# Query and key norm and rope for two token tiles at a time, without the cast, sums taken one step ahead

## The chip, the cores and the metric
The kernel runs on all 8 cores of one Trainium2 chip. Each core handles 2 of the 16 sequences, with no exchange between cores. The metric is the device time of the slowest core in microseconds (us).

## The reference
One layer of a bidirectional encoder on x of 16 x 2048 tokens x 1024 features. What matters here is the attention branch:

```python
h = _rmsnorm(x, g_mix[l]); proj = h @ w_in[l]
q_a, k_a, v_a, cx, cb, cc, q_m, gate_logits = jnp.split(proj, IN_SPLITS, axis=-1)
q_a = _partial_rope(_rmsnorm(q_a.reshape(b, s, 12, 64), g_qn_attn[l]), cos, sin)
k_a = _partial_rope(_rmsnorm(k_a.reshape(b, s, 12, 64), g_kn_attn[l]), cos, sin)
# rmsnorm(t, g) = t * rsqrt(mean(t*t, -1) + eps) * g, over the 64 values of a head
# partial rope on the first 16 of 64: t1, t2 = t[..., :8], t[..., 8:16]
#   [t1*cos - t2*sin, t2*cos + t1*sin], the other 48 pass through
for gi, (window, dilation) in enumerate(((128, 1), (512, 4), (2048, 16))):
    o_g, lse_g = _dilated_attention(q_a[:, :, gi], k_a[:, :, gi], v_a[:, :, gi], window, dilation)
```

Each of the 3 groups has 4 heads of 64. The branch is joined with a gated convolution and a cross-attention by gates and an output projection; then comes a mixture of 32 experts. None of these parts is touched by the change.

## The kernel before, in words
The five engines have one program each and meet in barriers between stages. For each of the core's 2 sequences (b) the stages are: row norm, attention, memory and convolution, merge, output projection; after both come routing and the experts.

The attention stage runs over 3 groups g. In each group there are 16 token tiles of 128 tokens. A tile n is one projection of 8 matmuls to the 4 query and 4 key heads of the group (512 columns) into one of four PSUM banks, PF[n % 4]. Tiles go in pairs pr = 0 to 7. I call this part of a group the pair loop; after it come the value projections, the scores and the weighted sums, which the change doesn't touch. For a pair the order of the engines' programs is this:

- TensorE (PE), in `attention` of `tensor_program`: the 16 matmuls of pair pr, then `qk_transposes(pr - 1)`: 8 transposes of the pair before from qkb to PSUM bank PB[n % 2]. A tile's transposes wait for the semaphore s_qrot (rope written) and for the copy out of PB of tile n - 2 (s_qkT). A projection waits until its bank has been read by the norm's multiply of tile n - 4 (s_qkn).
- ScalarE (ACT), in `attention` of `scalar_program`: squares of the two tiles (sqb), two square roots on the sums, two casts of the normed tiles to bf16 (qkn to qkb), then `qkT_write(pr - 1)`: four copies of the transposed tiles from PB to qkT.
- VectorE (DVE), in `attention` of `vector_program`: two sums of squares (L987), two reciprocals (L990), two multiplies of the 512 PSUM values by the head's factor (L996), two gains on the first 16 values of each head (L1000), eight rope products of 64 values (L1011), and four rope sums of 64 values (L1017 and L1018), which overwrite the first 16 values of each head in qkb after the cast.

All these waits are in the engine's own program order: an engine that waits does nothing of what is behind.

GpSimd (POOL) issues weight loads. At the end of the attention stage it waits for the last value projection (s_vmm), issues eight loads for the next stage and only then goes into the barrier.

Of the kernel before, what the change touches and what calls it, by code (L numbers as in the profile page):

```python
# [27 lines left out]
KB = 1024  # L28
# [70 lines left out]
def build_nc():  # L99
# [79 lines left out]
    den = ar.alloc("den", [64, SEQ // 2], F32)  # L179
    sqb = [ar.alloc("sqb%d" % i, [128, 512], F32) for i in range(2)]  # L180
    qkn = [ar.alloc("qkn%d" % i, [128, 8, 64], F32) for i in range(2)]
    qkb = [ar.alloc("qkb%d" % i, [128, 8, 64], BF16) for i in range(4)]
    rp = [ar.alloc("rp%d" % i, [128, 4, 8, 8], F32) for i in range(4)]
    s8 = [ar.alloc("s8%d" % i, [128, 8], F32) for i in range(2)]
    PT = [ar.alloc("PT%d" % i, [128, 2, 256], BF16) for i in range(4)]
# [126 lines left out]
    s_qrt, s_qrc, s_qkn = sem("qk_sqrt"), sem("qk_recip"), sem("qk_normed")  # L312
    s_qg, s_qkb, s_qrp = sem("qk_gained"), sem("qk_cast"), sem("qk_roped_parts")
    s_qrot, s_qtr, s_qkT = sem("qk_rotated"), sem("qk_transposed"), sem("qkT_written")
# [60 lines left out]
    def tensor_program(e):  # L375
# [13 lines left out]
        def attention(b):  # L389
            for g in range(3):  # L390
# [6 lines left out]
                def qk_transposes(pr):  # L397
                    for i in (2 * pr, 2 * pr + 1):
                        n = bg * 16 + i
                        e.wait_ge(s_qrot, 2 * (n + 1))  # L400
                        if n >= 2:
                            e.wait_ge(s_qkT, 2 * (n - 1))
                        qf = qkb[n % 4][:].rearrange("p h d -> p (h d)")
                        for j in range(4):
                            ins = e.transpose(out=PB[n % 2][:, j, :], in_=qf[:, j * 128:(j + 1) * 128], identity=ident[:])
                        ins.then_inc(s_qtr, 1)
# [3 lines left out]
                for pr in range(8):  # L410
                    for i in (2 * pr, 2 * pr + 1):
                        n = bg * 16 + i
                        st = 128 * (i % nt) * dil + i // nt
                        sel = slice(st, st + 127 * dil + 1, dil)
                        if n >= 4:
                            e.wait_ge(s_qkn, n - 3)
                        proj(PF[n % 4][:], lambda k: hT[:, k, sel], lambda k: wqkv[g % 2][:, k, 0:512], 8).then_inc(s_qmm, 1)
                    if pr >= 1:
                        qk_transposes(pr - 1)
# [31 lines left out]

                e.wait_ge(s_qkn, 16 * (bg + 1))
                e.wait_ge(s_qkT, 32 * (bg + 1))
# [251 lines left out]
    def scalar_program(e):  # L705
# [9 lines left out]
        def attention(b):  # L715
            for g in range(3):
                bg = b * 3 + g

                def qkT_write(pr):
                    for i in (2 * pr, 2 * pr + 1):  # L720
# [5 lines left out]
                                     scale=gcol[:, 1:2]).then_inc(s_qkT, 1)  # L726

                for pr in range(8):
                    n0 = bg * 16 + 2 * pr
                    for p in range(2):  # L730
                        n = n0 + p
                        e.wait_ge(s_qmm, n + 1)
                        if n >= 2:
                            e.wait_ge(s_qss, n - 1)
                        e.activation(out=sqb[p][:], in_=PF[n % 4][:], func=AF.Square).then_inc(s_qsq, 1)
                    for p in range(2):
                        n = n0 + p
                        e.wait_ge(s_qss, n + 1)
                        e.activation(out=s8[p][:], in_=s8[p][:], func=AF.Sqrt, scale=1.0 / 64, bias=eps_c[:, 0:1]).then_inc(s_qrt, 1)
                    for p in range(2):  # L740
                        n = n0 + p
                        e.wait_ge(s_qg, n + 1)
                        if n >= 4:
                            e.wait_ge(s_qtr, n - 3)
                        e.activation(out=qkb[n % 4][:], in_=qkn[p][:], func=AF.Copy).then_inc(s_qkb, 1)
                    if pr >= 1:
                        qkT_write(pr - 1)
# [191 lines left out]
    def vector_program(e):  # L939
# [38 lines left out]
        def attention(b):  # L978
            for g in range(3):
                dil = DIL[g]  # L980
                nt = SEQ // dil // 128
                bg = b * 3 + g
                for pr in range(8):
                    n0 = bg * 16 + 2 * pr
                    for p in range(2):
                        e.wait_ge(s_qsq, n0 + p + 1)
                        e.tensor_reduce(out=s8[p][:], in_=sqb[p][:].rearrange("p (h d) -> p h d", h=8), axis=AX.X, op=ALU.add).then_inc(s_qss, 1)  # L987
                    for p in range(2):
                        e.wait_ge(s_qrt, n0 + p + 1)
                        e.reciprocal(out=s8[p][:], in_=s8[p][:]).then_inc(s_qrc, 1)  # L990
                    for p in range(2):
                        n = n0 + p
                        e.wait_ge(s_qrc, n + 1)
                        if n >= 2:
                            e.wait_ge(s_qkb, n - 1)
                        e.tensor_tensor(out=qkn[p][:], in0=PF[n % 4][:].rearrange("p (h d) -> p h d", h=8),  # L996
                                        in1=s8[p][:].unsqueeze(2).to_broadcast([128, 8, 64]), op=ALU.mult).then_inc(s_qkn, 1)
                    for p in range(2):
                        e.wait_ge(s_qkn, n0 + p + 1)
                        e.tensor_tensor(out=qkn[p][:, :, 0:16], in0=qkn[p][:, :, 0:16], in1=gqkB[:, :, 0:16], op=ALU.mult).then_inc(s_qg, 1)  # L1000
                    for p in range(2):
                        n = n0 + p
                        ti = g * 16 + 2 * pr + p
                        cB = cosT[:, ti, :].unsqueeze(1).to_broadcast([128, 8, 8])
                        sB = sinT[:, ti, :].unsqueeze(1).to_broadcast([128, 8, 8])
                        t1, t2 = qkn[p][:, :, 0:8], qkn[p][:, :, 8:16]
                        e.wait_ge(s_qg, n + 1)
                        if g == 0 and pr == 0:
                            e.wait_ge(s_sin, 2 * b + 2)
                        for q, (a, w) in enumerate(((t1, cB), (t2, sB), (t2, cB), (t1, sB))):  # L1010
                            e.tensor_tensor(out=rp[n % 4][:, q], in0=a, in1=w, op=ALU.mult).then_inc(s_qrp, 1)  # L1011
                    for p in range(2):
                        n = n0 + p
                        e.wait_ge(s_qrp, 4 * n + 4)
                        e.wait_ge(s_qkb, n + 1)
                        r_ = rp[n % 4]
                        e.tensor_tensor(out=qkb[n % 4][:, :, 0:8], in0=r_[:, 0], in1=r_[:, 1], op=ALU.subtract).then_inc(s_qrot, 1)  # L1017
                        e.tensor_tensor(out=qkb[n % 4][:, :, 8:16], in0=r_[:, 2], in1=r_[:, 3], op=ALU.add).then_inc(s_qrot, 1)  # L1018
                v0 = vbase(b, g)
# [618 lines left out]
```

## Time and profile before
| what | value |
|---|---|
| median of 3 runs | 3013.59 us (3012.09 to 3017.66) |
| the profiled execution | 3018.16 us |
| its span, slowest core (core 3) | 3016.4 us |
| spans of the 8 cores | 2970.7 to 3016.4 us |
| mean granted TensorE clock of the cores | 0.879 to 0.893 |
| busy in the span: PE, DVE, ACT, POOL | 77%, 45%, 33%, 23% |
| first projection to last transposes of the six pair loops | 56.9, 57.2, 56.4, 57.3, 57.4, 56.5 us |

Times are of one execution, read on the slowest core. The six pair loops are two sequences by three groups. The granted clock is a share of 2.4 GHz.

### The profile page before, as it was taken

What the parts mean: (1) busy time and instruction counts of PE and PEld (TensorE: products, weight loads), DVE (VectorE), ACT (ScalarE), POOL (GpSimd) and SP (SyncE); (2) the same over time, 40 slices, a digit from 0 to 9 for tenths busy, and PEclk for the clock granted to TensorE, in tenths of its full rate; (3) what the DMA queues carried; (4) which work ended last, traced back from release to release, by engine and by line L of the source; (5) the groups of instructions that cost most, each with busy time, mean ns of one, the idle gap of its engine ahead of it and who ended that gap; (6) DMA issues with size and microseconds to landing.
All of it is one profiled execution on the core that took longest, in us unless ns stands there. A gap on an engine that the chain in (4) does not pass through costs nothing.

```text
span 3016.4 us, 41384 instructions; the slowest of 8 cores (2970.7 to 3016.4 us)
## 1 busy us (share of the span) xinstructions
PE 2318.9 (77%) x12564; PEld 1175.2 (39%) x12564; DVE 1354.7 (45%) x2828; ACT 986.3 (33%) x1929; POOL 684.8 (23%) x719
## 2 busy tenths in 40 slices
PE   2778788899987558777988999773766778667774
PEld 1345434344435424443433444452433334333332
DVE  5677645434434566664543444468421222122221
ACT  3656633422222346655343222230111122111211
POOL 0120000011000012001000100000355566555654
PEclk9788889999997778888999999886988889888887
DMA  6999748368537779986562581743688887988887
GB/s 160 108 112 120 102 66 98 49 85 116 71 55 195 173 140 117 111 107 98 76 87 44 92 116 20 162 153 123 206 201 209 201 208 130 240 194 201 163 196 123
DMA packets 117796, 394.35 MB, mean 131 GB/s; under 512 B 23622, under 2 KB 24646, under 8 KB 112848
## 3 DMA queue, kind: packets, MB, share of 16 engines
q0 software_dynamic: 93408, 328.82, 64.0%
q1 hardware_dynamic: 24176, 62.89, 6.8%
q8 instruction: 110, 1.80, 0.3%
q14 instruction: 102, 0.84, 0.1%
HBM read 659.26 MB, written 175.64 MB: 277 GB/s over the span
## 4 chain that ended last, share of the span: by engine, by line
PE 46%; DMA 23%; issue 11%; DVE 9%; ACT 6%; POOL 2%; POOLq 2%; DVEq 0%; ACTq 0%; SPq 0%
PE pf L386 32%; DMA out<-yt,rowi 17%; PE pb L386 7%; DMA wall<-wst,widx 2%; POOLq L371 2%; DMA xres<-x 2%; DVE s L987 2%; DMA xt<-x 1%; PE pf L628 1%; PE pf L447 1%; ACT qkT L723 1%; ACT qkT L725 1%; PE pf L468 1%; DVE ycv L1080 1%; PE pf L603 1%
## 5 line engine op out<-in xcount | busy, mean ns | idle before, releaser
L386 PE MATMUL pf<-wall,xgT 128*128 128x512 bf16 x1520 | 413.2, 421 | 227.7 <-DMA wall<-wst,widx 224.7
L1447 POOL DMA_INDIRECT out<-yt,rowi x190 | 303.9, 1599 | 311.8 <-DMA out<-yt,rowi 264.7
L386 PE MATMUL pf<-hT,wmg 128*128 128x512 bf16 x1536 | 346.3, 382 | 5.2 <-DVEq L371 5.2
L1299 DVE TENSOR_TENSOR actb<-pf,sa 128x512 bf16<-128x512 f32 x95 | 65.7, 692 | 575.0 <-PE pf L386 569.2
L386 PEld LDWEIGHTS pf<-wall,xgT 128*128 128x128 bf16 x1520 | 153.5, 106 | 428.3 <-issue 315.4
L860 ACT ACTIVATE sg<-pf 128x512 f32<-128x512 f32 x192 | 114.7, 597 | 413.3 <-PE pf L386 404.6
L386 PE MATMUL pf<-hT,wcv 128*128 128x512 bf16 x960 | 230.2, 394 | 3.2 <-DVE memT L951 2.2
L386 PEld LDWEIGHTS pf<-hT,wmg 128*128 128x128 bf16 x1536 | 151.2, 99 | 190.2 <-issue 11.9
L386 PE MATMUL pf<-wqkv,hT 128*128 128x512 bf16 x768 | 205.8, 431 | 19.9 <-POOLq L371 18.6
L894 ACT ACTIVATE sa<-pf 128x512 f32<-128x512 f32 x95 | 56.8, 598 | 458.4 <-PE pf L386 458.4
L386 PE MATMUL pf<-wall,actT 128*128 128x512 bf16 x760 | 179.5, 379 | 1.0 <-ACT actT L900 1.0
L1137 DVE TENSOR_TENSOR mtmp<-pf,sg 128x512 f32<-128x512 f32 x64 | 44.3, 692 | 265.1 <-PE pf L386 261.1
L1374 POOL DMA_DIRECT2D wcv<-w_cv x24 | 13.1, 559 | 624.6 <-PE pb L386 624.6
L1432 POOL DMA_INDIRECT wall<-wst,widx x95 | 100.3, 1056 | 218.9 <-DVE widx L1263 184.0
L1426 POOL DMA_DIRECT2D wst<-w_exp x192 | 100.1, 579 | 203.0 <-DVEq L371 203.0
L386 PEld LDWEIGHTS pf<-hT,wcv 128*128 128x128 bf16 x960 | 95.1, 101 | 117.4 <-issue 18.7
L386 PEld LDWEIGHTS pf<-wqkv,hT 128*128 128x128 bf16 x768 | 93.6, 125 | 114.2 <-issue 65.9
L906 ACT ACTIVATE yt<-pf,roww 128x512 f32<-128x512 f32 x95 | 65.4, 688 | 214.8 <-PE pf L386 176.8
L1378 POOL DMA_DIRECT2D wmg<-w_mg x48 | 26.0, 556 | 481.8 <-PE pf L386 359.9
L386 PE MATMUL pb<-wqkv,hT 128*128 128x256 bf16 (+1 forms) x848 | 128.1, 300 | 6.5 <-ACT qkT L725 6.5
L381 PE MATMUL pb<-ident,hb 128*128 128x128 bf16 x288 | 36.4, 306 | 121.7 <-DVE hb L947 121.7
L386 PE MATMUL pf<-wout,mT 128*128 128x512 bf16 x512 | 124.7, 401 | 5.4 <-DVEq L371 5.4
(232 smaller groups left out, 3846.0 us busy)
## 6 DMA issues: line engine op xcount, KB each, us to landing
wst<-w_exp POOLq DMA_DIRECT2D x192, 512.0 KB, 28.6
xt<-x SPq DMA_DIRECT2D x32, 512.0 KB, 5.2
xres<-x SPq DMA_DIRECT2D x32, 512.0 KB, 4.2
out<-x1t SPq DMA_DIRECT2D x64, 256.0 KB, 2.5
wmg<-w_mg POOLq DMA_DIRECT2D x32, 384.0 KB, 7.0
wqkv<-w_qkv POOLq DMA_DIRECT2D x18, 512.0 KB, 9.5
wcv<-w_cv POOLq DMA_DIRECT2D x24, 384.0 KB, 6.3
h2s<-h2b SPq DMA_DIRECT2D x32, 256.0 KB, 2.5
```

The lines of the kernel that those rows point to most:

```text
L371: e.drain().then_inc(s_bar, 1)
L381: ins = e.transpose(out=PB[n % 2][:, k, :], in_=src[:, k * 128:(k + 1) * 128], identity=ident[:])
L386: ins = e.matmul(out, lhsT=lhs(k), rhs=rhs(k), start=k == 0, stop=k == nk - 1)
L860: e.activation(out=sg[j][:], in_=PF[j][:], func=AF.Sigmoid).then_inc(s_sg, 1)
L894: e.activation(out=sa[b % 2][:], in_=PF[0][:], func=AF.Silu).then_inc(s_sil, 1)
L906: e.activation(out=yt[b % NY][:, 0:512], in_=PF[2][:], func=AF.Copy, scale=roww[:, b:b + 1]).then_inc(s_yA, 1)
L987: e.tensor_reduce(out=s8[p][:], in_=sqb[p][:].rearrange("p (h d) -> p h d", h=8), axis=AX.X, op=ALU.add).then_inc(s_qss, 1)
L1137: e.tensor_tensor(out=mtmp[0][:], in0=PF[3][:], in1=sg[0][:], op=ALU.mult).then_inc(s_mg, 1)
L1299: e.tensor_tensor(out=actb[b % 2][:], in0=PF[1][:], in1=sa[b % 2][:], op=ALU.mult).then_inc(s_mul, 1)
L1426: e.dma_start(out=WST[ex * 128:(ex + 1) * 128, c], in_=W_EXP[ex, :, c]).then_inc(s_st, 16)
L1432: e.indirect_dma_start(out=wall[:, q * WROW:(q + 1) * WROW], out_offset=None, in_=WST, in_offset=bass.IndirectOffsetOnAxis(ap=widx[:, b:b ...
L1447: e.indirect_dma_start(out=OUT[h], out_offset=bass.IndirectOffsetOnAxis(ap=rowi[:, b:b + 1], axis=0), in_=yt[b % NY][:, h * 512:(h + 1) * ...
```

## The change
The pair is handled as one block. DVE takes the sums of squares of a pair in one instruction of 1024 values and its 16 reciprocals in one; the multiply is split, per tile, into the first 16 values of each head (to an f32 tile qr) and the other 48 (straight to bf16 in qkb); gain, rope products and rope sums cover both tiles at once. ScalarE's cast is gone, and with it the semaphore s_qkb; its square root covers both tiles. In each step pr, DVE first takes the sums of pair pr + 1, and ScalarE first squares and roots pair pr + 1, before either goes on. The order of TensorE's instructions stays; its transposes of a pair wait for the rope of both tiles.

```diff
--- before.py
+++ after.py
@@ -177,11 +177,12 @@
     vext = ar.alloc("vext", [128, 20, 4, 128], BF16)
     acc = ar.alloc("acc", [128, 4, SEQ], F32)
     den = ar.alloc("den", [64, SEQ // 2], F32)
-    sqb = [ar.alloc("sqb%d" % i, [128, 512], F32) for i in range(2)]
-    qkn = [ar.alloc("qkn%d" % i, [128, 8, 64], F32) for i in range(2)]
-    qkb = [ar.alloc("qkb%d" % i, [128, 8, 64], BF16) for i in range(4)]
-    rp = [ar.alloc("rp%d" % i, [128, 4, 8, 8], F32) for i in range(4)]
-    s8 = [ar.alloc("s8%d" % i, [128, 8], F32) for i in range(2)]
+    sqb = ar.alloc("sqb", [128, 2, 512], F32)
+    qkb = [ar.alloc("qkb%d" % i, [128, 2, 8, 64], BF16) for i in range(2)]
+    qr = ar.alloc("qr", [128, 2, 8, 16], F32)
+    rp = ar.alloc("rp", [128, 4, 2, 8, 8], F32)
+    s8 = [ar.alloc("s8%d" % i, [128, 16], F32) for i in range(2)]
+    ar.off = R_OFF + 100 * KB
     PT = [ar.alloc("PT%d" % i, [128, 2, 256], BF16) for i in range(4)]
     rdl = [den[:, 0:512], den[:, 512:1024]]
 
@@ -310,7 +311,7 @@
     s_vone = sem("vext_ones_set")
     s_qmm, s_qsq, s_qss = sem("qk_projected"), sem("qk_squared"), sem("qk_sumsq")
     s_qrt, s_qrc, s_qkn = sem("qk_sqrt"), sem("qk_recip"), sem("qk_normed")
-    s_qg, s_qkb, s_qrp = sem("qk_gained"), sem("qk_cast"), sem("qk_roped_parts")
+    s_qg, s_qrp = sem("qk_gained"), sem("qk_roped_parts")
     s_qrot, s_qtr, s_qkT = sem("qk_rotated"), sem("qk_transposed"), sem("qkT_written")
     s_vmm, s_vev = sem("v_projected"), sem("v_written")
     s_smm, s_exp, s_msk = sem("scores_done"), sem("scores_exped"), sem("scores_masked")
@@ -395,12 +396,13 @@
                 e.wait_ge(s_wq[g % 2], 48 * (2 * b + g // 2 + 1 if g % 2 == 0 else b + 1))
 
                 def qk_transposes(pr):
-                    for i in (2 * pr, 2 * pr + 1):
-                        n = bg * 16 + i
-                        e.wait_ge(s_qrot, 2 * (n + 1))
+                    e.wait_ge(s_qrot, 2 * (bg * 8 + pr + 1))
+                    for p in range(2):
+                        n = bg * 16 + 2 * pr + p
+                        e.wait_ge(s_qkn, 2 * (n + 1))
                         if n >= 2:
                             e.wait_ge(s_qkT, 2 * (n - 1))
-                        qf = qkb[n % 4][:].rearrange("p h d -> p (h d)")
+                        qf = qkb[(bg * 8 + pr) % 2][:, p].rearrange("p h d -> p (h d)")
                         for j in range(4):
                             ins = e.transpose(out=PB[n % 2][:, j, :], in_=qf[:, j * 128:(j + 1) * 128], identity=ident[:])
                         ins.then_inc(s_qtr, 1)
@@ -413,7 +415,7 @@
                         st = 128 * (i % nt) * dil + i // nt
                         sel = slice(st, st + 127 * dil + 1, dil)
                         if n >= 4:
-                            e.wait_ge(s_qkn, n - 3)
+                            e.wait_ge(s_qkn, 2 * (n - 3))
                         proj(PF[n % 4][:], lambda k: hT[:, k, sel], lambda k: wqkv[g % 2][:, k, 0:512], 8).then_inc(s_qmm, 1)
                     if pr >= 1:
                         qk_transposes(pr - 1)
@@ -449,7 +451,7 @@
                                            start=first and s == 0, stop=last, skip_group_check=True)
                     ins.then_inc(s_pv, 1)
 
-                e.wait_ge(s_qkn, 16 * (bg + 1))
+                e.wait_ge(s_qkn, 32 * (bg + 1))
                 e.wait_ge(s_qkT, 32 * (bg + 1))
                 v_proj(0)
                 for vi, (r, j, l0, n) in enumerate(VT[g]):
@@ -725,24 +727,21 @@
                         e.activation(out=qkT[:, 2:4, i * 128:(i + 1) * 128], in_=PB[n % 2][:, 2:4, :], func=AF.Copy,
                                      scale=gcol[:, 1:2]).then_inc(s_qkT, 1)
 
+                def squares(pr):
+                    P = bg * 8 + pr
+                    for p in range(2):
+                        n = 2 * P + p
+                        e.wait_ge(s_qmm, n + 1)
+                        if P >= 1:
+                            e.wait_ge(s_qss, P)
+                        e.activation(out=sqb[:, p, :], in_=PF[n % 4][:], func=AF.Square).then_inc(s_qsq, 1)
+                    e.wait_ge(s_qss, P + 1)
+                    e.activation(out=s8[P % 2][:], in_=s8[P % 2][:], func=AF.Sqrt, scale=1.0 / 64, bias=eps_c[:, 0:1]).then_inc(s_qrt, 1)
+
+                squares(0)
                 for pr in range(8):
-                    n0 = bg * 16 + 2 * pr
-                    for p in range(2):
-                        n = n0 + p
-                        e.wait_ge(s_qmm, n + 1)
-                        if n >= 2:
-                            e.wait_ge(s_qss, n - 1)
-                        e.activation(out=sqb[p][:], in_=PF[n % 4][:], func=AF.Square).then_inc(s_qsq, 1)
-                    for p in range(2):
-                        n = n0 + p
-                        e.wait_ge(s_qss, n + 1)
-                        e.activation(out=s8[p][:], in_=s8[p][:], func=AF.Sqrt, scale=1.0 / 64, bias=eps_c[:, 0:1]).then_inc(s_qrt, 1)
-                    for p in range(2):
-                        n = n0 + p
-                        e.wait_ge(s_qg, n + 1)
-                        if n >= 4:
-                            e.wait_ge(s_qtr, n - 3)
-                        e.activation(out=qkb[n % 4][:], in_=qkn[p][:], func=AF.Copy).then_inc(s_qkb, 1)
+                    if pr + 1 < 8:
+                        squares(pr + 1)
                     if pr >= 1:
                         qkT_write(pr - 1)
                 qkT_write(7)
@@ -980,42 +979,47 @@
                 dil = DIL[g]
                 nt = SEQ // dil // 128
                 bg = b * 3 + g
+                def sums(pr):
+                    P = bg * 8 + pr
+                    e.wait_ge(s_qsq, 2 * P + 2)
+                    if P >= 2:
+                        e.wait_ge(s_qkn, 4 * (P - 1))
+                    e.tensor_reduce(out=s8[P % 2][:], in_=sqb[:].rearrange("p t (h d) -> p (t h) d", h=8), axis=AX.X, op=ALU.add).then_inc(s_qss, 1)
+
+                sums(0)
                 for pr in range(8):
-                    n0 = bg * 16 + 2 * pr
+                    P = bg * 8 + pr
+                    kb = qkb[P % 2]
+                    if pr + 1 < 8:
+                        sums(pr + 1)
+                    e.wait_ge(s_qrt, P + 1)
+                    e.reciprocal(out=s8[P % 2][:], in_=s8[P % 2][:]).then_inc(s_qrc, 1)
+                    e.wait_ge(s_qrc, P + 1)
+                    if P >= 1:
+                        e.wait_ge(s_qrp, 4 * P)
+                    if P >= 2:
+                        e.wait_ge(s_qtr, 2 * (P - 1))
                     for p in range(2):
-                        e.wait_ge(s_qsq, n0 + p + 1)
-                        e.tensor_reduce(out=s8[p][:], in_=sqb[p][:].rearrange("p (h d) -> p h d", h=8), axis=AX.X, op=ALU.add).then_inc(s_qss, 1)
-                    for p in range(2):
-                        e.wait_ge(s_qrt, n0 + p + 1)
-                        e.reciprocal(out=s8[p][:], in_=s8[p][:]).then_inc(s_qrc, 1)
-                    for p in range(2):
-                        n = n0 + p
-                        e.wait_ge(s_qrc, n + 1)
-                        if n >= 2:
-                            e.wait_ge(s_qkb, n - 1)
-                        e.tensor_tensor(out=qkn[p][:], in0=PF[n % 4][:].rearrange("p (h d) -> p h d", h=8),
-                                        in1=s8[p][:].unsqueeze(2).to_broadcast([128, 8, 64]), op=ALU.mult).then_inc(s_qkn, 1)
-                    for p in range(2):
-                        e.wait_ge(s_qkn, n0 + p + 1)
-                        e.tensor_tensor(out=qkn[p][:, :, 0:16], in0=qkn[p][:, :, 0:16], in1=gqkB[:, :, 0:16], op=ALU.mult).then_inc(s_qg, 1)
-                    for p in range(2):
-                        n = n0 + p
-                        ti = g * 16 + 2 * pr + p
-                        cB = cosT[:, ti, :].unsqueeze(1).to_broadcast([128, 8, 8])
-                        sB = sinT[:, ti, :].unsqueeze(1).to_broadcast([128, 8, 8])
-                        t1, t2 = qkn[p][:, :, 0:8], qkn[p][:, :, 8:16]
-                        e.wait_ge(s_qg, n + 1)
-                        if g == 0 and pr == 0:
-                            e.wait_ge(s_sin, 2 * b + 2)
-                        for q, (a, w) in enumerate(((t1, cB), (t2, sB), (t2, cB), (t1, sB))):
-                            e.tensor_tensor(out=rp[n % 4][:, q], in0=a, in1=w, op=ALU.mult).then_inc(s_qrp, 1)
-                    for p in range(2):
-                        n = n0 + p
-                        e.wait_ge(s_qrp, 4 * n + 4)
-                        e.wait_ge(s_qkb, n + 1)
-                        r_ = rp[n % 4]
-                        e.tensor_tensor(out=qkb[n % 4][:, :, 0:8], in0=r_[:, 0], in1=r_[:, 1], op=ALU.subtract).then_inc(s_qrot, 1)
-                        e.tensor_tensor(out=qkb[n % 4][:, :, 8:16], in0=r_[:, 2], in1=r_[:, 3], op=ALU.add).then_inc(s_qrot, 1)
+                        bank = PF[(2 * P + p) % 4][:].rearrange("p (h d) -> p h d", h=8)
+                        rs = s8[P % 2][:, p * 8:(p + 1) * 8].unsqueeze(2)
+                        e.tensor_tensor(out=qr[:, p], in0=bank[:, :, 0:16], in1=rs.to_broadcast([128, 8, 16]), op=ALU.mult).then_inc(s_qkn, 1)
+                        e.tensor_tensor(out=kb[:, p, :, 16:64], in0=bank[:, :, 16:64], in1=rs.to_broadcast([128, 8, 48]), op=ALU.mult).then_inc(s_qkn, 1)
+                    e.wait_ge(s_qkn, 4 * P + 3)
+                    e.tensor_tensor(out=qr[:], in0=qr[:], in1=gqkB[:, :, 0:16].unsqueeze(1).to_broadcast([128, 2, 8, 16]), op=ALU.mult).then_inc(s_qg, 1)
+                    ti = g * 16 + 2 * pr
+                    cB = cosT[:, ti:ti + 2, :].unsqueeze(2).to_broadcast([128, 2, 8, 8])
+                    sB = sinT[:, ti:ti + 2, :].unsqueeze(2).to_broadcast([128, 2, 8, 8])
+                    t1, t2 = qr[:, :, :, 0:8], qr[:, :, :, 8:16]
+                    e.wait_ge(s_qg, P + 1)
+                    if P >= 1:
+                        e.wait_ge(s_qrot, 2 * P)
+                    if g == 0 and pr == 0:
+                        e.wait_ge(s_sin, 2 * b + 2)
+                    for q, (a, w) in enumerate(((t1, cB), (t2, sB), (t2, cB), (t1, sB))):
+                        e.tensor_tensor(out=rp[:, q], in0=a, in1=w, op=ALU.mult).then_inc(s_qrp, 1)
+                    e.wait_ge(s_qrp, 4 * P + 4)
+                    e.tensor_tensor(out=kb[:, :, :, 0:8], in0=rp[:, 0], in1=rp[:, 1], op=ALU.subtract).then_inc(s_qrot, 1)
+                    e.tensor_tensor(out=kb[:, :, :, 8:16], in0=rp[:, 2], in1=rp[:, 3], op=ALU.add).then_inc(s_qrot, 1)
                 v0 = vbase(b, g)
 
                 def evac(vi):
```

## Rows read from the trace of the kernel before

**Rows 1.** Page of the profile: busy time by engine, and shares of the last-ending chain.
```profile
PE 2318.9 (77%) x12564; PEld 1175.2 (39%) x12564; DVE 1354.7 (45%) x2828; ACT 986.3 (33%) x1929; POOL 684.8 (23%) x719
...
PE 46%; DMA 23%; issue 11%; DVE 9%; ACT 6%; POOL 2%; POOLq 2%; DVEq 0%; ACTq 0%; SPq 0%
```

**Rows 2.** Windows, first and last pair loop: stretch, length, busy per engine, clock, DMA.
```profile
73.90:130.80 56.90, 41.60 (x184) 17.53 (x185) 39.09 (x160) 31.54 (x75) 14.07 (x20) 0.79 0.88 104
...
1284.80:1341.30 56.50, 38.15 (x184) 21.70 (x185) 40.80 (x162) 32.88 (x76) 0.00 (x0) 0.87 1.00 122
```

**Rows 3.** Timeline, one pair's turn: start us, length us, engine, line, tiles, [idle before].
```profile
97.65 0.42 PE L405 MATMUL pb<-ident,qkb 128*128 128x128 bf16 x4 [0.31 <-ACT qkT L725]
...
97.90 4.38 PE L386 MATMUL pf<-wqkv,hT 128*128 128x512 bf16 x16
98.10 1.28 DVE L987 TENSOR_REDUCE s<-sqb 128x8 f32<-128x512 f32 x2 [1.53 <-ACT sqb L735]
...
99.47 0.30 ACT L739 ACTIVATE s<-s,eps_c 128x8 f32<-128x8 f32 x1 [0.29 <-DVE s L987]
...
100.05 1.29 DVE L996 TENSOR_TENSOR qkn<-pf,s 128x512 f32<-128x512 f32 x2
...
101.25 0.48 DVE L1000 TENSOR_TENSOR qkn<-qkn,cst 128x128 f32<-128x128 f32 x2
...
101.68 1.15 ACT L745 ACTIVATE qkb<-qkn 128x512 bf16<-128x512 f32 x2 [1.91 <-DVE qkn L1000]
...
103.15 0.22 DVE L1018 TENSOR_TENSOR qkb<-rp 128x64 bf16<-128x64 f32 x1
...
104.16 1.10 ACT L735 ACTIVATE sqb<-pf 128x512 f32<-128x512 f32 x2
...
104.88 0.69 DVE L987 TENSOR_REDUCE s<-sqb 128x8 f32<-128x512 f32 x1 [1.52 <-ACT sqb L735]
```

**Rows 4.** Groups of instructions by line and form up to 1500 us.
```profile
L987 DVE TENSOR_REDUCE s<-sqb 128x8 f32<-128x512 f32 x96 | 61.9, 681 | 90.8 <-ACT sqb L735 90.6
...
L1011 DVE TENSOR_TENSOR rp<-qkn,sinT 128x64 f32<-128x64 f32 x192 | 42.0, 219 | 0.2 <-issue 0.2
...
L1000 DVE TENSOR_TENSOR qkn<-qkn,cst 128x128 f32<-128x128 f32 x96 | 23.2, 283 | 0.0
```

**Rows 5.** Timeline of VectorE, two instructions of which the second needs the first's result.
```profile
6.13 0.56 DVE L966 TENSOR_TENSOR ang<-posf,invf 128x384 f32<-128x384 f32 x1
6.80 0.36 DVE L969 TENSOR_SCALAR angk<-ang 128x384 f32<-128x384 f32 x1
```

**Rows 6.** Timeline of TensorE: starts and ends of pair loops, blocks at several clocks.
```profile
73.94 9.33 PE L386 MATMUL pf<-wqkv,hT 128*128 128x512 bf16 x32 [18.62 <-POOLq L371]
84.55 0.69 PE L405 MATMUL pb<-ident,qkb 128*128 128x128 bf16 x8 [1.28 <-DVE qkb L1017]
85.07 4.37 PE L386 MATMUL pf<-wqkv,hT 128*128 128x512 bf16 x16
...
130.83 1.32 PE L405 MATMUL pb<-ident,qkb 128*128 128x128 bf16 x8 [5.57 <-ACT qkT L725]
...
284.51 3.63 PE L386 MATMUL pf<-wqkv,hT 128*128 128x512 bf16 x16
...
291.29 5.32 PE L386 MATMUL pf<-wqkv,hT 128*128 128x512 bf16 x16
...
1186.58 7.07 PE L386 MATMUL pf<-wqkv,hT 128*128 128x512 bf16 x32
```

**Rows 7.** Windows with the granted clock (third from the end) behind long and short pauses.
```profile
98.00:104.00 6.00, 4.57 (x22) 1.79 (x19) 4.88 (x20) 3.41 (x9) 0.00 (x0) 0.81 0.96 98
...
131.00:134.00 3.00, 1.77 (x12) 1.17 (x11) 0.00 (x0) 1.99 (x6) 0.00 (x0) 0.50 0.90 83
```

**Rows 8.** The chain that ended last, at the first attention stage's end.
```profile
351.22 1.04 PE pb L386 x8
...
356.00 24.94 POOLq L371
```

## The prediction
> **What bounds the kernel now.** I read the page of the profile first. The chain that ended last holds much more TensorE than VectorE or ScalarE over the whole span [rows 1], but that is an average over stages with different limits, so I went to the stage that the change is in. The windows over the six pair loops show it: in 56.5 to 56.9 us PE is busy 38 to 42, DVE 39 to 41, ACT 31 to 33 [rows 2]. No engine is full, so what sets the pace is a chain of waits between them, and the question is how one pair hands over to the next.
>
> The timeline of one pair's turn shows that chain [rows 3]. DVE's sums start at 98.10 and again, for the next pair, at 104.88: a pitch of 6.78 us. In between: both sums end at 99.38, the second root is done at 99.77, the multiplies run from 100.05, the gains from 101.25, ScalarE's casts from 101.68 to 102.83, then (in ScalarE's order) the four qkT copies, then the squares of the next pair from 104.16, and DVE's next sums wait 1.52 us for the first of them. DVE is done with the rope at 103.37. The projection of the next pair (97.90 to 102.28) lies wholly under this. So today the loop turns through DVE, cast, copies and squares, and TensorE works beside it. The projection has slack because a pair's squares are only needed a whole turn later.
>
> **What the change removes.** On ScalarE the two casts (1.15) and one root (0.30) per pair; neither stays on a path. On DVE 20 instructions per pair become 13. I price them from the rows: two 512-value sums take 1.28 where one takes 0.68, so an instruction without a wait starts 0.08 before the end of the one in front; durations are 0.219 for 64 values, 0.283 for 128 and 0.681 for 512 [rows 4], about 1.05 ns per further value, which gives by estimate 0.42 for 256, 0.54 for 384 and 1.22 for 1024. Where the second instruction needs the first's result it starts 0.11 after its end (6.69 to 6.80) [rows 5]. A step of DVE in the new order, from the start of the sums:
> - sums of 1024 values: 1.22 less the overlap of 0.08, 1.14
> - reciprocal 0.20 and the wait for it 0.11: 0.31
> - multiplies 0.20 + 0.46 + 0.20 + 0.46: 1.32
> - gain of 256 values and the wait: 0.53
> - four rope products of 128 values, three at 0.20, the last 0.28 and the wait 0.11: 0.99
> - two rope sums: 0.20 + 0.28 = 0.48
>
> Sum 4.77, against 5.27 before (98.10 to 103.37) [rows 3], of which about half a microsecond was waiting for roots. The new form has few sizes that no row shows (1024, 384 and 256 values, a PSUM read that skips part of each head); bounds for the whole step are 4.3 (no wait costs anything) and 5.27 (nothing is saved). The root of a pair now lies a step ahead and is hidden.
>
> **What it adds.** The sums of pair P+2 now stand at the head of DVE's step P+1, and everything of step P+1 is queued behind them: reciprocal, multiplies, rope. They need the squares of P+2, and those need the projection of P+2. The order on TensorE has not changed: projection of P+2 stands behind the transposes of pair P, as the rows show (transposes at 97.65, projection at 97.90) [rows 3]. And the transposes of P need the rope of P, the last thing in DVE's step P. So the circle is closed over one step: rope of P, transposes of P, projection of P+2, squares of P+2, sums of P+2, rest of step P+1, rope of P+1. Before, the same circle ran over two turns, since the sums of P+2 opened step P+2 and not P+1. Nothing can lie beside anything else on it. Its length per pair:
> - DVE's step: 4.77
> - from DVE to PE: 0.09, as from the sums' end at 99.38 to the root at 99.47 [rows 3]; I take 0.10
> - eight transposes until the projection starts: 0.52 at a good clock (84.55 to 85.07), 1.32 where PE had paused for 5.57 us [rows 6]; I take 0.90
> - sixteen matmuls: 3.63 at full clock, 4.37 in the first group, 5.32 in a block that follows a pause of 2.21 us [rows 6]
> - the square of the second tile and a hand-over at both ends: 0.61 + 0.10 = 0.71 (the first tile's lies under the second's matmuls) [rows 3]
>
> For the matmuls the clock is the open point. PE will pause from the end of a projection to the next transposes: 0.71 + 4.77 + 0.10 = 5.6 us in every turn. The stretch at 131.00, behind the pause of 5.57 us, has a granted clock of 0.50, the 1.2 GHz level; the stretch at 98.00, with pauses under 1.5 us, has 0.81, the upper level held back [rows 6, 7]. So each restart is at the lower level and the block gets back to the upper one on the way, as in the block of 5.32; part of the slow time now falls on the transposes, so I take 4.9, which is 5.32 less the 0.4 or so that the transposes carry. The bounds are 3.63 (never low) and 7.26 (twice that, low throughout). The Trainium skill (TensorE: Matmul & The Clock Gate, The HAM clock gate) says that an idle array falls to 1.2 GHz and that sustained work releases it. By that rule alone, with every restart slow, the result would be 3240 or more, and the trace agrees with 0.50 behind the long pause.
>
> Turn: 4.77 + 0.10 + 0.90 + 4.90 + 0.71 = 11.4 us, against 6.78.
>
> A pair loop has eight pairs. Its start: both first projections run through (9.33 down to 7.07, the mean of the six is 8.0) [rows 6], then 0.71 and the first step 4.77: rope of pair 0 at 13.5. Then six turns of 11.4 (68.3) for pairs 1 to 6. Step 7 has no sums in front: 4.77 less 1.14 = 3.6. Sum 85.4 to the last transposes, where the mean before is 56.95 (56.9 to 57.4, and 56.4) [rows 2]. So 28.4 us more per loop, times six: 171 us.
>
> **Edits that cost nothing.** qkT_write(pr - 1) now stands behind squares and root of pair pr + 1. The copies end about 0.1 + 0.3 + 1.5 = 1.9 after the sums, DVE has 3.6 of its step left, so the transposes behind it don't wait. If that cover of 1.7 were gone the excess would be added to each turn. The single sqb, qr and rp are free when they are needed, because the circle leaves nothing in flight. The double qkb is free two steps on. Waits of the next part (value projection behind the last copies) are as before. The barrier behind the stage stays rigid: POOL's eight loads are issued behind the last value projection (351.22) and then take 24.94 us [rows 8], so a longer attention moves them all; it neither hides nor returns anything. The lengthened loop runs beside a queue of expert weight transfers (DMA share 0.88 to 1.00 [rows 2]), which then simply ends sooner.
>
> **Total.** 3018.16 (the profiled execution; its span is 3016.4) + 171 = 3189. That execution is 4.6 above the median of the runs, so 3184.
>
> **Rivals.**
> - *The clock holds.* The pause doesn't lower it: matmuls 3.63 and transposes 0.52, turn 9.7, loop 13.5 + 58.4 + 3.6 = 75.5, +111: 3125. At the held-back 4.37 the turn is 10.5 and the result 3154. For: 4.37 for all blocks in much of the first groups, whatever the pauses of about 1.3 before them. Against: 0.50 behind 5.57 us [rows 6, 7].
> - *The clock is low throughout.* Matmuls 7.26, transposes 1.32, turn 14.2, loop 102, +271: 3284; with a block that is low for three quarters about 3240. For: pauses as long as the work. Against: every block that I see behind a pause ends fast, 16 matmuls at 5.32 or 32 at 9.33 behind 18.62 idle [rows 6].
> - *The other side: the shorter DVE step decides.* If TensorE had the projection of P+2 done by the time that step P ends, sums would never wait, and the turn would be the larger of DVE's 4.77 and PE's 4.37 + 0.52: 4.9. Seven turns by 1.9, six loops: 79 us less, 2935. It becomes faster than before from a turn under 6.6 (where 13.5 + 6 turns + 3.6 = 56.95). For it speaks that both busy sums fit. Against it: PE's program order. The Trainium skill (VectorE: DVE Perf Modes, Rules for kernel authors) says to minimise the number of chained Vector instructions; by that rule alone 20 to 13 is a gain, and the rows agree on the size of the step, but the step isn't what the turn is made of.
> - *No change:* the longer loop hides behind the barrier's 24.94 us. Only if POOL's loads were not tied to the value projection, which they are [rows 8].
>
> **Chances.** Forecast (turns 10.8 to 12.2) 0.6, clock holds 0.18, clock low 0.15, faster 0.04, no change (within 0.2%, about what a measurement of this kernel can tell) 0.03. The likeliest case is 3184. The range leaves out the last two and a part of the low clock's end: 3118 to 3256. Slower by over 0.2%: 0.93.
>
> **What the profile after would show.** DVE's sums, now one per pair, waiting for the second square by some 6 us in each turn; sums to sums 11.4 instead of 6.78; PE idle about 5.6 us before each group of eight transposes, released by the rope sums, and no idle time between transposes and projection; granted clock in the pair loop lower than 0.79 to 0.87; DVE's busy time in a loop down from 39 to about 35; the value and score part and all later stages as before. The prediction is wrong if sums don't wait for squares, if a DVE step is far from 4.8, or if later stages give back what the loops lose.

## The result, and the profile after
The changed kernel is slower: its time is 1.0728 times that of before (95% interval 1.0692 to 1.0764), which on 3012.84 us of before, measured beside it, is 3232 us. The median of its four runs is 3337 us, because in two of them one die ran at a lower clock; the ratio and all that follows leave such runs out. The profiled execution took 3239.4 us, 221 more than the profiled one of before (3018.16).

The six pair loops hold the loss. From the first projection to the last transposes they take 93.8, 93.7, 93.0, 95.1, 93.9 and 93.1 us, 93.75 on the mean, where before has 56.9: 36.8 times six is 221. On the mean of all eight cores a loop takes 93.9 us and not 56.8, and the rest of the kernel 2662 us and not 2656, where the cores of one execution of before differ by up to 46 us in that rest. The windows of the first and the last of them in the changed kernel answer to [rows 2] (stretch, length, busy PE, PE load, DVE, ACT, POOL, granted clock, DMA share, GB/s):

```profile
71.40:165.20 93.80, 46.60 (x184) 20.71 (x185) 36.18 (x104) 22.21 (x52) 14.04 (x20) 0.76 0.90 107
1462.30:1555.40 93.10, 45.43 (x184) 24.50 (x185) 37.93 (x106) 23.40 (x53) 0.00 (x0) 0.75 0.31 41
```

Over the six loops DVE is busy 37.1 us on the mean (40.1 before) and ACT 23.0 (32.5). PE is busy 46.1 us and not 39.0 with the same matmuls, at a granted clock of 0.72 to 0.76 (0.79 to 0.87 before). The rest is waiting. The timeline of one turn on DVE, with the transposes and the projection that follow on TensorE, answers to [rows 3]:

```profile
105.78 1.22 DVE L987 TENSOR_REDUCE s<-sqb 128x16 f32<-128x1024 f32 x1 [6.63 <-ACT sqb L737]
106.92 0.24 DVE L996 RECIPROCAL s<-s 128x16 f32<-128x16 f32 x1
107.40 0.29 DVE L1005 TENSOR_TENSOR qr<-pf,s 128x128 f32<-128x128 f32 x1 [0.24 <-DVE s L996]
107.61 0.55 DVE L1006 TENSOR_TENSOR qkb<-pf,s 128x384 bf16<-128x384 f32 x1
...
108.74 0.42 DVE L1008 TENSOR_TENSOR qr<-qr,cst 128x256 f32<-128x256 f32 x1
109.32 0.29 DVE L1019 TENSOR_TENSOR rp<-qr,cosT 128x128 f32<-128x128 f32 x1 [0.17 <-DVE qr L1008]
...
110.53 0.28 DVE L1022 TENSOR_TENSOR qkb<-rp 128x128 bf16<-128x128 f32 x1
...
118.43 1.22 DVE L987 TENSOR_REDUCE s<-sqb 128x16 f32<-128x1024 f32 x1 [7.61 <-ACT sqb L737]
```

```profile
111.18 1.01 PE L407 MATMUL pb<-ident,qkb 128*128 128x128 bf16 x8 [6.32 <-DVE qkb L1022]
111.98 5.53 PE L387 MATMUL pf<-wqkv,hT 128*128 128x512 bf16 x16
...
117.67 0.60 ACT L737 ACTIVATE sqb<-pf 128x512 f32<-128x512 f32 x1 [1.31 <-PE pf L387]
```

The reader sees one engine at work at a time. DVE works from 105.78 to 110.81, then PE transposes and projects to 117.51, ACT squares until 118.27, and only then do the next sums start. PE waits 6.32 us for the rope, DVE 7.61 for the squares, in a turn of 12.65 us. Before, the projection lay under DVE's work.

The groups by line (busy us, mean ns, idle before and its releaser) sum it up for the whole kernel; the sums' wait answers to the 90.8 us of [rows 4]:

```profile
L407 PE MATMUL pb<-ident,qkb 128*128 128x128 bf16 x384 | 48.5, 306 | 286.1 <-DVE qkb L1022 286.1
L987 DVE TENSOR_REDUCE s<-sqb 128x16 f32<-128x1024 f32 x48 | 58.6, 1220 | 324.4 <-ACT sqb L737 324.4
```

Behind the loops the order of waits is the same. The chain at the end of the first attention stage still has the last value projection, POOL's loads and the wait of the barrier, 23.40 us against the 24.94 of [rows 8]:

```profile
453.43 1.04 PE pb L387 x8
...
458.21 23.40 POOLq L372
```

### The profile page after: what moved, and what is told of

It reads as the page before. It is cut to its first block, busy times and chain, and to the rows that moved or that the text cites. A ratio compares the mean times of both kernels' runs of the same rounds, so it can differ in the third digit from the quotient of the medians.

```text
span 3237.0 us, 40422 instructions; the slowest of 8 cores (3209.7 to 3237.0 us)
## 1 busy us (share of the span) xinstructions
PE 2374.9 (73%) x12564; PEld 1199.0 (37%) x12564; DVE 1337.0 (41%) x2492; ACT 925.2 (29%) x1785; POOL 684.8 (21%) x719
## 4 chain that ended last, share of the span: by engine, by line
PE 49%; DMA 16%; issue 12%; DVE 12%; POOL 4%; ACT 4%; another core or an unknown queue 1%; POOLq 1%; DVEq 1%; ACTq 0%; SPq 0%
PE pf L387 36%; DMA out<-yt,rowi 11%; PE pb L387 6%; DMA wall<-wst,widx 2%; POOL out L1451 2%; DMA xres<-x 2%; DVE rp L1019 1%; PE pb L407 1%; PE pf L630 1%; POOL xg L1443 1%; PE pf L449 1%; DMA xt<-x 1%; POOLq L372 1%; DVE ycv L1084 1%
## 5 line engine op out<-in xcount | busy, mean ns | idle before, releaser
L407 PE MATMUL pb<-ident,qkb 128*128 128x128 bf16 x384 | 48.5, 306 | 286.1 <-DVE qkb L1022 286.1
L387 PE MATMUL pf<-wqkv,hT 128*128 128x512 bf16 x768 | 241.3, 485 | 18.5 <-POOLq L372 16.9
L387 PE MATMUL pf<-wall,actT 128*128 128x512 bf16 x760 | 191.5, 398 | 68.0 <-ACT actT L899 37.3
L387 PEld LDWEIGHTS pf<-hT,wmg 128*128 128x128 bf16 x1536 | 151.3, 99 | 191.3 <-issue 13.5
L987 DVE TENSOR_REDUCE s<-sqb 128x16 f32<-128x1024 f32 x48 | 58.6, 1220 | 324.4 <-ACT sqb L737 324.4
L737 ACT ACTIVATE sqb<-pf 128x512 f32<-128x512 f32 x96 | 56.8, 596 | 354.4 <-PE pf L387 354.4
L387 PEld LDWEIGHTS pf<-wqkv,hT 128*128 128x128 bf16 x768 | 102.5, 136 | 142.2 <-issue 107.5
L407 PEld LDWEIGHTS pb<-ident,qkb 128*128 128x128 bf16 x384 | 37.1, 137 | 306.2 <-issue 306.2
```

Of the source, the lines that this page charges most:

```text
L387: ins = e.matmul(out, lhsT=lhs(k), rhs=rhs(k), start=k == 0, stop=k == nk - 1)
L737: e.activation(out=sqb[:, p, :], in_=PF[n % 4][:], func=AF.Square).then_inc(s_qsq, 1)
L987: e.tensor_reduce(out=s8[P % 2][:], in_=sqb[:].rearrange("p t (h d) -> p (t h) d", h=8), axis=AX.X, op=ALU.add).then_inc(s_qss, 1)
```

## The experiments
Ratios are to before, measured on the same chip in the same rounds. Loop lengths are from the first projection to the last transposes: the mean of the six loops on the slowest core of the profiled execution, and the mean over the loops of all its eight cores.

| kernel | ratio (95%) | loop, us | loop, eight cores |
|---|---|---|---|
| before | 1 | 56.9 | 56.8 |
| changed | 1.0728 (1.0692 to 1.0764) | 93.75 | 93.9 |
| sums in the pair's own step | 0.9962 (0.9897 to 1.0026) | 55.7 | 53.7 |
| before, with only the sums ahead | 1.0608 (1.0522 to 1.0694) | 88.8 | 88.5 |
| changed, projection ahead of transposes | 1.0234 (1.0164 to 1.0304) | 70.2 | 69.4 |
| the same with six banks | 0.9934 (0.9851 to 1.0017) | 50.7 | 51.1 |
| the same again, more rounds | 0.9857 (0.9800 to 0.9914) | 51.7 | 51.5 |
| own step and six banks | 0.9855 (0.9790 to 0.9921) | 51.4 | 51.4 |
| before, with six banks and that order | 1.0002 (0.9966 to 1.0039) | 57.0 | 56.8 |
| changed, with filler matmuls | 1.0464 (1.0370 to 1.0557) | 82.65 | 82.4 |
| changed, TensorE's waits reordered | one execution, no interval | 91.6 | 91.9 |

**Sums in the pair's own step.** On both engines:

```diff
-                squares(0)
                 for pr in range(8):
-                    if pr + 1 < 8:
-                        squares(pr + 1)
+                    squares(pr)
...
-                    if pr + 1 < 8:
-                        sums(pr + 1)
+                    sums(pr)
```

> The changed kernel with the sums, squares and root of a pair back in the pair's own step; the instructions for two tiles and the missing cast stay. Theory A (the circle over one step: sums of P+2 at the head of step P+1 wait for a projection that stands behind the transposes of P): the circle runs over two turns again, 0.37 + 0.80 + 4.4 + 0.92 from rope to sums and 5.6 for the step, 12.1 for two, so about 6.1 us per pair, loops of 51 to 53 us against 56.95, kernel about 2985 us. Theory B (the new instructions themselves, the split multiply and the joint wait of both tiles, cost the time): loops stay above 80 us and the kernel above 3150.

The loops are 55.7 us and the interval of the ratio includes 1. So the instructions for two tiles, the split multiply and the joint wait cost nothing, and the loss goes with the placement of sums and squares alone. The gain is smaller than I had worked out (51 to 53): on this core two loops came out at 52.6 and 53.9, four at 55.8 to 57.5. One turn of the first loop takes 6.24 us from sums to sums, and the reciprocal in it shows DVE waiting for the root (start us, length us, idle before):

```profile
99.80 1.21 DVE L985 TENSOR_REDUCE s<-sqb 128x16 f32<-128x1024 f32 x1
...
101.51 0.25 DVE L992 RECIPROCAL s<-s 128x16 f32<-128x16 f32 x1 [0.51 <-ACT s L739]
...
106.04 1.22 DVE L985 TENSOR_REDUCE s<-sqb 128x16 f32<-128x1024 f32 x1 [0.62 <-ACT sqb L737]
```

The other cores of the same execution show what the longer loops have in common. On this core and on core 1 the granted clock stands at 0.81 in long stretches of the first sequence's loops, and at 0.5 in others; the other six cores never show 0.81 there. The first loop of this core (first line) and of core 3 (second line) in the form of [rows 2]:

```profile
73.90:129.70 55.80, 41.28 (x184) 17.95 (x185) 36.70 (x104) 21.77 (x52) 14.05 (x20) 0.79 0.88 105
73.80:124.90 51.10, 33.70 (x184) 15.56 (x185) 36.40 (x104) 21.53 (x52) 14.00 (x20) 0.97 0.89 103
```

DVE's work is nearly the same (36.7 and 36.4 us); PE's busy time is not (41.3 and 33.7). Of the 48 loops of the eight cores, the seven with a granted clock under 0.83 take 56.8 us on the mean (55.8 to 57.7) and the other 41 take 53.2 (50.7 to 55.7). So the mean of 53.7 is the better measure of this placement than the 55.7 of the slowest core: it is 3.1 us per loop below before, or 19 in all. The spans of the cores say the same: over the four runs of each that count, a core takes 2973.9 us on the mean against 2992.5 of before. The ratio is of the slowest core, and its interval is too wide for a gain of that size.

**Only the sums ahead.** The kernel before, cast and instructions per tile as they were, with four s8 tiles in place of two:

```diff
+                squares(0)
                 for pr in range(8):
                     n0 = bg * 16 + 2 * pr
+                    if pr + 1 < 8:
+                        squares(pr + 1)
...
+                sums(0)
                 for pr in range(8):
                     n0 = bg * 16 + 2 * pr
+                    if pr + 1 < 8:
+                        sums(pr + 1)
```

> The kernel before with one part of the change alone: squares, roots and sums of pair P+1 stand ahead of the rest of step P on both engines; instructions per tile and the cast as before. Theory A: the same slow turn without any new instruction, DVE about 5.0 + 0.37 + 0.80 + 5.4 + 0.9 = 12.5 us, up to 13 with the casts in the way, kernel 3230 to 3270 us. Theory B: no loss, 3013 us or a little less.

Loops of 88.8 us: this one placement turns the kernel before into a slow one, without any of the new instructions. The ratio is a little under what I expected. One turn, from transposes to transposes, is 12.4 us (247.31 to 259.71 in its trace):

```profile
247.31 1.31 PE L405 MATMUL pb<-ident,qkb 128*128 128x128 bf16 x8 [5.89 <-ACT qkT L725]
...
248.42 5.74 PE L386 MATMUL pf<-wqkv,hT 128*128 128x512 bf16 x16
...
255.08 0.69 DVE L996 TENSOR_REDUCE s<-sqb 128x8 f32<-128x512 f32 x1 [1.44 <-ACT sqb L735]
...
259.71 1.31 PE L405 MATMUL pb<-ident,qkb 128*128 128x128 bf16 x8 [5.55 <-ACT qkT L725]
```

Here the copies are named as releaser of the transposes and not the rope: with the casts ahead of them in ScalarE's order the copies out of the first bank end at 247.17, after the rope at 246.97. So at most 0.2 us of this turn are the copies' and not the rope's.

**TensorE's order.** The changed kernel with the transposes one pair later in TensorE's program, nothing else:

```diff
-                    if pr >= 1:
-                        qk_transposes(pr - 1)
+                    if pr >= 2:
+                        qk_transposes(pr - 2)
```
(the loop runs to `range(9)`, with no projection in its last turn)

> The changed kernel with only TensorE's order altered: the projection of pair P+2 stands ahead of the transposes of pair P, four banks as before. Theory A: the projection now waits for the multiply of P alone (bank read), not for rope and transposes: 0.37 + 4.4 + 0.92 + 1.14 + 0.5 + 0.7 = 8.0 to 8.9 us per pair, loops about 69 us, kernel about 3085 us. Theory B: no change against the changed kernel, about 3232 us.

Loops of 70.2 us against an expected 69, ratio 1.0234 against 1.024. The projection now waits for the multiply of the pair whose bank it takes, and no longer for the rope; its idle time in the first attention stage is 56.5 us by that releaser (L1007 is the multiply), the transposes' 26.0 (columns: us in total, times, longest):

```profile
PE pf L387 <- DVE qkb L1007: 56.5, 18, 4.0
...
PE pb L407 <- DVE qkb L1023: 26.0, 6, 5.9
```

**Six banks.** With `PF[n % 6]` in the projection, squares and multiply, the projection waits for `s_qkn >= 2 * (n - 5)`, and once per group for the last reader of banks 4 and 5.

> As the last one, with six PSUM banks for the projected tiles in place of four, so that the projection of P+2 waits for nothing of step P. Theory A: the wait is gone, DVE's step of 5.0 or TensorE's 4.4 + 0.8 sets the pace, about 5.2 us per pair, loops about 50 us, kernel about 2970 us, faster than both. Theory B: stays above 3150 us. If only the clock were the cause (theory C), pauses of TensorE must vanish too for any gain.

> The kernel with six banks and TensorE's changed order once more, with more rounds, beside the last one on the same chip. Its loops were 50.7 us on the mean against 56.9; six of them are 37 us, 1.2 per cent of the kernel. Theory A: a ratio of 0.985 to 0.992. If the loops' gain is given back in a later stage: 1.00.

The wait is gone and with it the loss: loops of 50.7 and 51.7 us, 5 to 6 below before. The first measurement's interval just holds 1, the second, with more rounds, gives 0.9857. In most turns DVE's sums follow the rope without waiting, or by a few tenths, and a turn is 4.95 to 5.5 us; in some it is near 7, where a block of matmuls takes 5.3:

```profile
101.47 0.28 DVE L1025 TENSOR_TENSOR qkb<-rp 128x128 bf16<-128x128 f32 x1
101.67 1.21 DVE L990 TENSOR_REDUCE s<-sqb 128x16 f32<-128x1024 f32 x1
...
107.10 1.22 DVE L990 TENSOR_REDUCE s<-sqb 128x16 f32<-128x1024 f32 x1 [0.40 <-ACT sqb L740]
```

**Own step and six banks.**

> Sums, squares and root in the pair's own step, and TensorE's order with six banks (projection a pair further ahead). Theory A: rope no longer stands ahead of any projection that is needed soon; DVE sets the pace with its 5.0 us step and waits about 0.9 for the root of its own pair (sums' end, root 0.31, two hand-overs), so about 5.5 us per pair, against 5.2 where the sums are a step ahead; the start is shorter by one projection. Loops about 50 to 52 us, kernel 2965 to 2985 us, no clear difference from the kernel with six banks.

As expected there is no difference from the last one: 0.9855, loops of 51.4 us. Taking the sums a step ahead shows no gain even where it does no harm. It saves DVE the wait for the root (0.50 per turn, below), but DVE's first reciprocal then stands behind the sums of the second pair and their projection, and comes 10.7 us into a loop and not 8.2 (means of all loops of the eight cores, six banks in both).

```profile
203.63 1.21 DVE L988 TENSOR_REDUCE s<-sqb 128x16 f32<-128x1024 f32 x1
205.35 0.25 DVE L995 RECIPROCAL s<-s 128x16 f32<-128x16 f32 x1 [0.50 <-ACT s L742]
...
209.18 1.21 DVE L988 TENSOR_REDUCE s<-sqb 128x16 f32<-128x1024 f32 x1
```

**Before, with six banks and that order.**

> The kernel before with TensorE's changed order and six banks alone, all instructions of VectorE and ScalarE as before. Theory A: its turn of 6.78 us runs through the sums, roots, multiplies, gains, casts, copies and squares, and TensorE is beside it, so the projections a pair further ahead change nothing: loops of 56 to 57 us, kernel within 0.3 per cent of before. Rival: the projection's place was worth the whole gain of the kernel with six banks: loops about 51 us, ratio 0.987.

Ratio 1.0002, loops of 57.0 us. The projection's place has no price in the kernel before, as TensorE isn't on its turn. So the order and the banks alone bring nothing; the instructions for two tiles without the cast bring some 3 of 56.8 us per loop by themselves, with the sums in their own step, and the projections that are not tied to the rope another 2. Together that is 5.4 us per loop or 32 in all, 1.1% of the kernel, within the intervals of the two best kernels (1.4% on the mean). The split is read from loop lengths of one execution each; the ratios don't separate it.

**Filler matmuls.** This kernel does work whose result is never read, to keep TensorE busy in its pause:

```diff
                     if pr >= 1:
+                        if pr == 1 and bg > 0:
+                            e.wait_ge(s_oev, 16 * bg)
+                        for q in range(20):
+                            e.matmul(PF[5][:], lhsT=hT[:, q % 8, 0:128],
+                                     rhs=wqkv[g % 2][:, q % 8, 0:512], start=True, stop=True)
                         qk_transposes(pr - 1)
```

> The changed kernel with 20 extra 512-column matmuls per turn on TensorE between a projection and the next transposes, into PSUM bank 5, which nobody reads (4.3 us of the pause of 6.3 at full clock). They lie in the pause and do none of the kernel's work. Theory A with the clock as a part of its price (an idle TensorE restarts at the lower level): the 16 matmuls go from 5.5 to 3.6 or 4.4 us and the transposes from 0.8 to 0.5, turn from 12.6 to 10.6 to 11.4, loops of 80 to 86 us against 93.8, kernel 45 to 80 us below the changed one, so 3150 to 3190 us, still slower than before. Theory C (all of the loss is the clock): back to about 3010 us. If the clock has no part: about 3232 us, or more where the fillers overrun the pause.

Loops of 82.65 us, 11.1 below the changed kernel; the ratio falls from 1.0728 to 1.0464. Nothing of the circle was altered but TensorE's activity: DVE's step (5.04), the hand-over to TensorE (0.36 in most turns) and the square with its hand-overs (0.92) are the same in both traces. Blocks of the changed kernel in the second loop (first fence) and of this one (second):

```profile
226.93 1.01 PE L407 MATMUL pb<-ident,qkb 128*128 128x128 bf16 x8 [6.32 <-DVE qkb L1022]
227.74 5.68 PE L387 MATMUL pf<-wqkv,hT 128*128 128x512 bf16 x16
239.73 1.01 PE L407 MATMUL pb<-ident,qkb 128*128 128x128 bf16 x8 [6.32 <-DVE qkb L1022]
240.54 6.10 PE L387 MATMUL pf<-wqkv,hT 128*128 128x512 bf16 x16
```

```profile
217.53 0.61 PE L407 MATMUL pb<-ident,qkb 128*128 128x128 bf16 x8 [2.01 <-DVE qkb L1026]
217.99 3.62 PE L387 MATMUL pf<-wqkv,hT 128*128 128x512 bf16 x16
227.92 0.61 PE L407 MATMUL pb<-ident,qkb 128*128 128x128 bf16 x8 [2.00 <-DVE qkb L1026]
```

Sixteen matmuls take 3.62 us where they took 5.68 and 6.10, the projection starts 0.46 us after the transposes and not 0.81, and the turn is 10.4 us. The granted clock of this loop is 0.95, that of the changed kernel's second loop 0.74. The lower clock is thus about 11 of the 37 us that a loop lost, and the circle the other 26.

**TensorE's waits.** The changed kernel with the waits for s_qkn and s_qkT of both tiles ahead of the one for the rope:

> The changed kernel, with TensorE's waits for the multiplies and for the copies out of the transposes' banks standing ahead of its wait for the rope, for both tiles. All are long satisfied when the rope ends. In the changed kernel 0.37 us pass from the end of the last rope sum (110.81) to the first transpose (111.18), where the kernel before has 0.14 (180.90 to 181.04). If the waits queued behind the rope's wait make this, it falls to 0.1 to 0.2, a turn by 0.2 and the kernel by about 7 us; if it lies in VectorE's longer instructions or in the hand-over itself, it stays at 0.37.

The rope ends at 227.36 and the first transpose starts at 227.51, 0.15 us later, where the changed kernel has 0.37. All 42 hand-overs of the core are 0.14 or 0.15 us. One execution gave 3227 us, which alone says nothing on 7 us; its loops are 91.6 us, 2.1 shorter, of which seven hand-overs are 1.6. The pause is 6.10 instead of 6.32:

```profile
227.08 0.28 DVE L1023 TENSOR_TENSOR qkb<-rp 128x128 bf16<-128x128 f32 x1
```

```profile
227.51 1.01 PE L408 MATMUL pb<-ident,qkb 128*128 128x128 bf16 x8 [6.10 <-DVE qkb L1023]
```

## Why the prediction was right, and which terms were off
**The circle.** Right. The step it rests on is that the sums of P+2 open step P+1 while the projection of P+2 stands behind the transposes of P. Moving the sums alone makes the kernel slow, moving them back makes it good, and untying the projection removes the loss in two steps of the size worked out, first 1.0234, then below 1.

**Its length.** Mis-sized. The forecast turn was 11.4 us, the measured one is 12.6. By terms:

| term | forecast | measured |
|---|---|---|
| DVE's step | 4.77 | 5.03 |
| DVE to PE | 0.10 | 0.37 |
| transposes to projection | 0.90 | 0.81 |
| sixteen matmuls | 4.90 | 5.41 (mean of 36 blocks, 4.54 to 6.17) |
| square and hand-overs | 0.71 | 0.92 |

In the DVE step the instructions' own durations were as estimated (1.22, 0.55, 0.42). The waits between dependent ones were not: from the reciprocal's start to the multiply 0.48 us and not 0.31. For the hand-over I had taken a pair of ACT and DVE; on TensorE two further waits stood behind the one for the rope, which is the 0.2 us that the reordered waits give back. The matmuls are the largest term, 4.90 for 5.41. I had read the block of 5.32 as one that restarts at the lower level, and subtracted the slow time that its transposes would carry. They carry none: the clock was still high at the transposes and fell only within the block. The first four of the transposes in front of it, then the granted clock (third from the end) at the transposes and inside the block:

```profile
290.34 0.38 PE L405 MATMUL pb<-ident,qkb 128*128 128x128 bf16 x4 [2.21 <-ACT qkT L725]
```

```profile
290.30:291.30 1.00, 0.62 (x9) 0.50 (x10) 0.00 (x0) 1.00 (x4) 0.00 (x0) 1.00 0.91 90
292.00:295.00 3.00, 3.00 (x9) 1.18 (x8) 2.61 (x8) 0.60 (x2) 0.00 (x0) 0.50 1.03 83
```

So the 0.4 had no ground in that row. In the changed kernel all transposes behind a pause do start at 0.50, and the blocks behind them take 4.54 to 6.17 us, 5.41 on the mean, a little more than 5.32. The turns sum to 7 us per loop more than forecast. The start of a loop (14.5 to the first transposes, forecast 13.5) adds 1.0, and the last step (3.83 for 3.6) 0.2: together 8.3, six times 50. That is the distance from 171 to 221 us, and from 3184 to 3232.

**What costs nothing.** Right for the copies (the transposes' releaser is the rope in all turns), for the barrier, and for the later stages. Of the signs named, DVE's busy time in a loop is off: 37.1 us and not about 35.

**The clock rivals.** Neither held. The clock neither stays up (0.72 to 0.76 in the loops, 0.79 to 0.87 before) nor is low throughout: no block of 16 reached 7.26. What the clock costs, 11 us per loop, was shown by the fillers. The Trainium skill's rule (TensorE: Matmul & The Clock Gate, The HAM clock gate), that an idle array falls to 1.2 GHz, gave the right direction, and the trace agrees with 0.50 at every restart. That 3240 was nearer to 3232 than my sum is luck: it took blocks that are low for three quarters, which is about 6.35 us (1.75 times 3.63) where 5.41 was measured, and so made up for the terms that the sum had too small.

**The rival on the other side.** Its mechanism is real but needed two edits that the change doesn't have. With them the turn is 5 to 5.5 us, little above DVE's step, with some of 7 where a block of matmuls is slow, and the kernel 1.4% faster than before, which is about half of the 79 us that I gave for it (43 of 3013). The 79 were too many even by my own terms: I took 1.9 off seven turns, but with the start of 13.5, six turns of 4.9 and the last step of 3.6 a loop is 46.5 us, 10.4 less than 56.95, and six of them make 63.

## What to carry to other kernels
Before work is taken one step ahead on one engine, follow what it reads back through every engine's program order: a look-ahead on DVE needs the producer on TensorE to be a step further ahead too, with the banks for it, or the loop closes over one step and its parts add up. When engines take turns, TensorE's pause also lowers its clock, so price its work from blocks that follow pauses at least as long. Put the waits that are long satisfied ahead of the one that will block.

## What the runs showed of the hardware
Waits that are already satisfied but stand behind the blocking one still cost time: 0.22 us per turn between DVE's last result and TensorE's first transpose (0.37 against 0.15). And work that nobody needs can make a kernel faster: twenty matmuls in a pause of 6.3 us shortened the loops by 11.1 us of 93.75, through the granted clock (from 0.74 to 0.95 in the second loop), while DVE's and ScalarE's terms of the turn stayed as they were. A third thing is that cores of one execution can have different clocks in the same loop: 0.79 on one and 0.97 on another, with loops of 55.8 and 51.1 us, so a loop length is read from all cores before it is called the kernel's.
